# Row pitch and start of the split input tiles, and the order of the last weight pieces of an expert

### Which function is being tuned?

```python
def swiglu(t, wg, wu, wd):
    return (jax.nn.silu(t @ wg) * (t @ wu)) @ wd

def moe_swiglu(h, router, wg, wu, wd):
    ...
    for e in range(N_EXPERTS):
        out = out + combine[:, e:e + 1].astype(t.dtype) * swiglu(t, wg[e], wu[e], wd[e])

def ffn_sublayer(h, shift, scale, gate, w_in, w_out, g, b):
    y = swiglu_2(modulate(h, shift, scale), w_in, w_out)
    return layer_norm_2(ALPHA_2 * h + FFN_RES * gate * y, g, b)
```

### What does the change do?

The tiles UH and UL keep their size but are read and written through two views that begin 48 elements (192 bytes) into the tile. The stages of the first block up to the dense feed-forward use rows of 320 elements (1280 bytes), with the meta tokens at the start of the row; the mixture and the second block use rows of 512 elements (2048 bytes), which begin with the first of the 256 tokens. All row pitches are thus multiples of 256 bytes. MIXH and MIXL get rows of 320. FREE, a small tile that lies ahead of the hidden tiles, grows from 4 to 16 elements. In the mixture VectorE takes the usual order of weight pieces at the last two down steps of every expert.

```diff
@@ constants
+U_ROW, U_AT = 320, 48
...
@@ tiles
         H = sb("H", [P, KC, TALL])
-        UH = sb("UH", [P, KC, TALL], F32R)
-        UL = sb("UL", [P, KC, TALL], F32R)
+        UHF = sb("UH", [P, KC * TALL], F32R)
+        ULF = sb("UL", [P, KC * TALL], F32R)
+        UH1, UL1 = [t[:, U_AT:U_AT + KC * U_ROW].rearrange("p (k t) -> p k t", k=KC) for t in (UHF, ULF)]
+        UH2, UL2 = [t[:, U_AT:U_AT + KC * T2].rearrange("p (k t) -> p k t", k=KC) for t in (UHF, ULF)]
...
-        FREE = sb("FREE", [P, 4])
+        FREE = sb("FREE", [P, 16])
...
-                MIXH = sb("MIXH", [P, KC, L1], F32R, sub)
-                MIXL = sb("MIXL", [P, KC, L1], F32R, sub)
+                MIXH = sb("MIXH", [P, KC, U_ROW], F32R, sub)
+                MIXL = sb("MIXL", [P, KC, U_ROW], F32R, sub)
@@ TensorE, experts
-                        pair_step(p, i, s, chunks(UH, c0, n), chunks(UL, c0, n), U_IDX[name] if k == 0 else None)
+                        uh, ul = (chunks(UH1, c0, n), chunks(UL1, c0, n)) if name == "ffn" else (chunks(UH2, 0, n), chunks(UL2, 0, n))
+                        pair_step(p, i, s, uh, ul, U_IDX[name] if k == 0 else None)
@@ TensorE, in_steps
-                        pair_step(p, 0, s, chunks(UH, c0, n), chunks(UL, c0, n), u)
+                        pair_step(p, 0, s, chunks(UH2, c0 - NMETA, n), chunks(UL2, c0 - NMETA, n), u)
@@ TensorE, straight
-            def straight(name, c0, n, u=True, ranges=None, xh=UH, xl=UL):
+            def straight(name, c0, n, u=True, ranges=None, xh=UH1, xl=UL1):
...
-            straight("wo1", NMETA, SEQ, False)
+            straight("wo1", 0, SEQ, False, None, UH2, UL2)
@@ VectorE, low_u (the ScalarE writers of UH change in the same way)
-                    dve.tensor_tensor(UL[:, c, c0:c0 + n], full, UH[:, c, c0:c0 + n].bitcast(F32),
+                    uh, ul = (UH2[:, c, 0:n], UL2[:, c, 0:n]) if name in ("moe", "fb1") else (UH1[:, c, c0:c0 + n], UL1[:, c, c0:c0 + n])
+                    dve.tensor_tensor(ul, full, uh.bitcast(F32),
                                       ALU.subtract).then_inc(s_ul, 1)
@@ VectorE, experts
-                    closing = moe and isinstance(i, int) and i == N_EXP - 1
+                    closing = moe
...
                         if m < KC - 2 or closing:
                             ahead(p, i, s, (0,))
                         elif m == KC - 1:
                             ahead(p, i, s - 1, (0,))
```

More of the change, by code:

```diff
@@ L587, in build @@
                 a.valuesof = lambda it, grp, nt, col: VS1[0:nt, col:col + HD]
-                a.u0 = 0
+                a.uh, a.ul = UH1, UL1
             else:
@@ L603, in build @@
                     a.valuesof = lambda it, grp, nt, col: QKV[0:nt, 10 + grp, col:col + HD]
-                a.u0 = NMETA
+                a.uh, a.ul = UH2, UL2
             a.sink = name != "na"
@@ L1253, in _ @@
                         groups = [(PS[4 * (s % 2) + 2 * m + b][:, 0:n],
-                                   [(k * 256 + m * P, UH[:, 4 * b + k, c0:c0 + n], UL[:, 4 * b + k, c0:c0 + n])
+                                   [(k * 256 + m * P, UH1[:, 4 * b + k, c0:c0 + n], UL1[:, 4 * b + k, c0:c0 + n])
                                     for k in range(KCV)], True, True) for m in range(2)]
@@ L1356, in make @@
                     act.wait_ge(s_ln, LN_BASE[ln] + c + 1)
-                    act.activation(UH[:, c, c0:c0 + n], H[:, c, c0:c0 + n], ACT.Copy).then_inc(s_uh, 1)
+                    act.activation(UH2[:, c, 0:n] if name == "moe" else UH1[:, c, c0:c0 + n], H[:, c, c0:c0 + n], ACT.Copy).then_inc(s_uh, 1)
                 return 1, make
@@ L1363, in make @@
                     act.wait_ge(s_um, UM_IDX[name] * KC + c + 1)
-                    act.activation(UH[:, c, c0:c0 + n], TMP[:, c % 4, 0:n], ACT.Copy).then_inc(s_uh, 1)
+                    act.activation(UH2[:, c, 0:n], TMP[:, c % 4, 0:n], ACT.Copy).then_inc(s_uh, 1)
                 return 2, make
@@ L1397, in beside_moe @@
                     act.wait_ge(s_um, UM_IDX["fa0"] * KC + c + 1)
-                    act.activation(UH[:, c, L1:TALL], TMP[:, c % 4, 0:CTX], ACT.Copy).then_inc(s_uh, 1)
+                    act.activation(UH2[:, c, SEQ:T2], TMP[:, c % 4, 0:CTX], ACT.Copy).then_inc(s_uh, 1)
             def experts(name, n):
@@ L1492, in pair @@
                     act.wait_ge(s_ot, a.it0 + it + 1)
-                    act.activation(UH[:, bass.ds(it, 1), a.u0 + a.lo:a.u0 + a.hi].rearrange("p a t -> p (a t)"),
+                    act.activation(a.uh[:, bass.ds(it, 1), a.lo:a.hi].rearrange("p a t -> p (a t)"),
                                    PS[7][:, a.lo:a.hi], ACT.Copy).then_inc(s_ath, 1)
@@ L1539, in _ @@
                     act.wait_ge(s_ln, LN_BASE[f"cv{i}"] + c + 1)
-                    act.activation(UH[:, 4 + c, c0:c0 + n], CONV[:, c, c0:c0 + n], ACT.Copy).then_inc(s_mixh, 1)
+                    act.activation(UH1[:, 4 + c, c0:c0 + n], CONV[:, c, c0:c0 + n], ACT.Copy).then_inc(s_mixh, 1)
                 p = ph[f"proj{i}"]
@@ L1577, in half_norm @@
                     act.wait_ge(s_hva, hn.base(c + 1))
-                    act.activation(UH[:, c, cols], TMP[:, 2 + c % 2, hn.t], ACT.Identity,
+                    act.activation(UH2[:, c, hn.t], TMP[:, 2 + c % 2, hn.t], ACT.Identity,
                                    bias=AB[:, hn.table, hn.half, 1, c:c + 1]).then_inc(s_uh, 1)
@@ L1738, in beside_moe @@
                     dve.wait_ge(s_uh, KC * U_IDX["fa0"] + c + 1)
-                    dve.tensor_tensor(UL[:, c, L1:TALL], TMP[:, c % 4, 0:CTX], UH[:, c, L1:TALL].bitcast(F32),
+                    dve.tensor_tensor(UL2[:, c, SEQ:T2], TMP[:, c % 4, 0:CTX], UH2[:, c, SEQ:T2].bitcast(F32),
                                       ALU.subtract).then_inc(s_ul, 1)
@@ L1865, in pair @@
                     dve.wait_ge(s_ath, a.it0 + it + 1)
-                    uu = slice(a.u0 + a.lo, a.u0 + a.hi)
-                    dve.tensor_tensor(UL[:, bass.ds(it, 1), uu].rearrange("p a t -> p (a t)"),
+                    uu = slice(a.lo, a.hi)
+                    dve.tensor_tensor(a.ul[:, bass.ds(it, 1), uu].rearrange("p a t -> p (a t)"),
                                       PS[7][:, a.lo:a.hi],
-                                      UH[:, bass.ds(it, 1), uu].rearrange("p a t -> p (a t)").bitcast(F32),
+                                      a.uh[:, bass.ds(it, 1), uu].rearrange("p a t -> p (a t)").bitcast(F32),
                                       ALU.subtract).then_inc(s_atl, 1)
@@ L1923, in _ @@
                     dve.wait_ge(s_mixh, (KCV + KC) * i + c + 1)
-                    dve.tensor_tensor(UL[:, 4 + c, c0:c0 + n], CONV[:, c, c0:c0 + n],
-                                      UH[:, 4 + c, c0:c0 + n].bitcast(F32), ALU.subtract).then_inc(s_mixl, 1)
+                    dve.tensor_tensor(UL1[:, 4 + c, c0:c0 + n], CONV[:, c, c0:c0 + n],
+                                      UH1[:, 4 + c, c0:c0 + n].bitcast(F32), ALU.subtract).then_inc(s_mixl, 1)
                 p = ph[f"proj{i}"]
@@ L2007, in half_norm @@
                         dve.wait_ge(s_uh, hn.u + u + 1)
-                        dve.scalar_tensor_tensor(UL[:, u, cols], TMP[:, 2 + u % 2, hn.t], AB[:, hn.table, hn.half, 1, u:u + 1],
-                                                 UH[:, u, cols].bitcast(F32), ALU.add, ALU.subtract).then_inc(s_ul, 1)
+                        dve.scalar_tensor_tensor(UL2[:, u, hn.t], TMP[:, 2 + u % 2, hn.t], AB[:, hn.table, hn.half, 1, u:u + 1],
+                                                 UH2[:, u, hn.t].bitcast(F32), ALU.add, ALU.subtract).then_inc(s_ul, 1)
                         u += 1
```

### What does the profiler show before the change?

One profiled execution on the slowest core, in us unless ns is written; L12 is line 12 of the kernel. 1 busy time (PEld: TensorE's weight loads), 2 busy tenths in 40 slices (PEclk: granted clock), 3 DMA queues, 4 the chain that ended last, 5 costly groups with the idle time before them and its releaser, 6 DMA issues.

```text
span 3588.0 us, 60908 instructions
## 1 busy us (share of the span) xinstructions
PE 3327.9 (93%) x23454; PEld 3010.1 (84%) x23454; DVE 1924.4 (54%) x3108; ACT 1500.7 (42%) x2548; POOL 568.8 (16%) x671
## 2 busy tenths in 40 slices
PE   7789998879999999999999999999999999988898
PEld 7679997669888898999988896699888988975898
DVE  6855559444444444566533653575336733565554
ACT  4335443343444444444422444554224522344444
POOL 3500008400000000022000241242002400130000
PEclk9779998689999999999999999999999999989999
DMA  5314544337677777655332451144324432340253
GB/s 215 125 47 139 177 154 156 92 122 263 254 272 274 260 255 264 220 186 178 135 118 76 169 179 44 50 141 147 106 80 168 169 100 94 114 153 1 102 186 100
DMA packets 101300, 545.87 MB, mean 152 GB/s; under 512 B 16577, under 2 KB 28993, under 8 KB 52330
## 3 DMA queue, kind: packets, MB, share of 16 engines
q1 hardware_dynamic: 84624, 454.93, 36.2%
q0 software_dynamic: 13568, 84.91, 7.1%
q10 hardware_dynamic: 2842, 2.34, 0.2%
HBM read 540.48 MB, written 11.04 MB: 154 GB/s over the span
## 4 chain that ended last, share of the span: by engine, by line
PE 83%; DVE 10%; ACT 4%; issue 2%; POOL 1%; DMA 0%; ACTq 0%; DVEq 0%; SPq 0%; POOLq 0%
PE PS L1008 24%; PE PS L1010 24%; PE PS L1009 24%; PE PS L1197 3%; DVE WL L1665 3%; DVE CONV L1892 3%; PE PS L1176 2%; PE PS L1047 2%; PE PS L1186 1%; ACT WH L1327 1%; POOL TMP L920 1%; PE PS L1151 1%; PE PS L1216 0%; DVE TMP L2003 0%; DVE RSTD L1682 0%
## 5 line engine op out<-in xcount | busy, mean ns | idle before, releaser
L1665 DVE TENSOR_TENSOR WL<-RAW,WH 128x1024 fp32r<-128x1024 f32 (+2 forms) x952 | 1075.3, 1133 | 994.1 <-ACT WH L1327 991.6
L1008 PE MATMUL PS<-UH,WH 128*128 128x256 f32 (+2 forms) x4800 | 1468.4, 306 | 118.4 <-issue 25.8
L1009 PE MATMUL PS<-UL,WH 128*128 128x256 f32 (+2 forms) x4800 | 1461.6, 304 | 0.0
L1010 PE MATMUL PS<-UH,WL 128*128 128x256 f32 (+2 forms) x4800 | 1459.0, 304 | 0.0
L1327 ACT ACTIVATE WH<-RAW 128x1024 fp32r<-128x1024 f32 (+2 forms) x952 | 913.6, 963 | 1094.6 <-PE PS L1010 1063.1
L1008 PEld LDWEIGHTS PS<-UH,WH 128*128 128x128 f32 x4800 | 928.2, 193 | 179.7 <-issue 129.4
L1010 PEld LDWEIGHTS PS<-UH,WL 128*128 128x128 f32 x4800 | 928.6, 193 | 31.2
L1009 PEld LDWEIGHTS PS<-UL,WH 128*128 128x128 f32 x4800 | 925.4, 193 | 32.4
L1008 PE MATMUL PS<-HIDH,WH 128*128 128x256 f32 (+2 forms) x1848 | 553.5, 300 | 0.0
L1009 PE MATMUL PS<-HIDL,WH 128*128 128x256 f32 (+2 forms) x1848 | 549.3, 297 | 0.0
L1010 PE MATMUL PS<-HIDH,WL 128*128 128x256 f32 (+2 forms) x1848 | 549.2, 297 | 0.0
(11 more groups left out here) (192 smaller groups left out, 2766.3 us busy)
## 6 DMA issues: line engine op xcount, KB each, us to landing
RAW<-in_w_gu SPq DMA_DIRECT2D x222, 1024.0 KB, 5.0
RAW<-in_w_dn SPq DMA_DIRECT2D x168, 704.0 KB, 4.1
MRAW<-in_w_mod POOLq DMA_DIRECT2D x36, 1024.0 KB, 5.3
TMP<-in_w_mod POOLq DMA_DIRECT2D x36, 1024.0 KB, 5.4
RAW<-in_w_in SPq DMA_DIRECT2D x30, 1024.0 KB, 5.4
RAW<-in_w_na SPq DMA_DIRECT2D x20, 1024.0 KB, 4.9
RAW<-in_w_o SPq DMA_DIRECT2D x12, 1024.0 KB, 5.0
RAW<-in_w_proj SPq DMA_DIRECT2D x8, 1024.0 KB, 5.0
```

The source lines that it names most:

```text
L1008: pe.matmul(ps, wh, mh, start=opens and x == 0, stop=False)
L1009: pe.matmul(ps, wh, ml, start=False, stop=False)
L1010: last = pe.matmul(ps, wl, mh, start=False, stop=closes and x == len(terms) - 1)
L1665: dve.tensor_tensor(WL[slot][:, 0:hi - lo], RAW[:, s % RAW_SLOTS, lo:hi], WH[slot][:, 0:hi - lo].bitcast(F32), ALU.subtract).then_inc(s_lo, 1)
```

### How fast was the old version?

| | |
|---|---|
| time, median of 3 runs (lowest, highest) | 3591.27 us (3587.92, 3592.32) |
| profiled execution: time, span | 3589.69 us, 3588.0 us |
| mean granted TensorE clock | 0.949 of full |
| TensorE matmul busy | 3327.9 us, 93% |
| VectorE, ScalarE, GpSimd busy | 1924.4 us (54%), 1500.7 us (42%), 568.8 us (16%) |
| chain of waits, by engine | TensorE 83%, VectorE 10%, ScalarE 4%, issue 2% |
| matmuls that read UH or UL / HIDH or HIDL | 14400 / 5544 |
| of the latter, 512 wide | 792 |

### What was predicted before the run?

TensorE, busy 93% of the span, was taken to bound the kernel. The terms summed as 3591 - 2 - 5 - 7 + 2 = 3579 us, shaded to 3582 us, range 3558 to 3597 us.

### Did it help?

Change in run time: -1.1%.

The kernel took 3548.39 us (3538.86 to 3561.73, 4 runs) against 3590.74 us (3587.92 to 3592.32, 4 runs): ratio 0.9886, 95% interval 0.9853 to 0.9918. It is 42 us faster, and its runs spread more than those of before. The granted clock of TensorE did not do it: it was 0.949 of full in the profile before and 0.947 after, and the run of the changed kernel that had 0.949 took 3538.86 us.

The account below looks back on a forecast made before the run.

Parts of the forecast that it names:

- One phase alone therefore seems to buy little.: 512-wide matmuls: HIDH's chunks, all at one phase, take 234 ns each, no faster than UH's with changing phase, 232 ns.
- The term for UH: 14,400 matmuls on UH: one phase for all chunks saves 0 to 1 ns each, 7 us in the middle.
- The term for HIDH: Wider FREE moves HIDH's start: 264 x 3 wide matmuls save 2 us, some 4,750 narrower ones 5 us.
- The order of the weight pieces: Ends of looped experts: VectorE's order doesn't make TensorE's 4.26 us pause, so changing it counts 0.
- a later eviction: Last two down steps of an expert: counted 0, loss up to 1 us an expert; the sum adds 2 us.
- the loop's end makes it: Looped experts: the loop's end causes the 4.26 us TensorE pause; where the loop is left it is 0.7 us.
- The way to the other side: UH's one phase is 1 ns worse than its former mean on 14,400 matmuls: 3600 us; slower by over 0.2%, 0.16.

### Why was the prediction wrong?

It forecast 3582 us (3558 to 3597) and the kernel took 3548: the direction was right, the size was a fifth of the true one. That the start chosen for UH was a fast one had no part in its working, so on UH even the direction was luck.

**The main cause, which it did not have.** How closely 256-wide matmuls follow each other depends on the distance in address, modulo 256 bytes, between the rows that TensorE streams and the weight block that it loads meanwhile. The change brought this distance to 192 almost everywhere: in the mean 113.8 ns a matmul on HIDH and 114.3 ns on UH, instead of 117.8 and 118.2. The proof is in two runs of the changed kernel. With the weight tiles (and H, which these matmuls do not read) moved by 64 bytes it took 3612 instead of 3548 us and the matmuls came every 119 ns; with weights and moving tiles moved by the same 64 bytes it took 3547 us, with 114.6 ns on UH and 113.5 ns on HIDH.

**"One phase alone therefore seems to buy little."** The step that failed. The prediction concluded it from HIDH, whose chunks had one phase (the same place within 256 bytes) and were no faster than those of UH, which had several. The observation was right, and one phase at any place is indeed not enough: with UH's rows starting 64 bytes into the tile instead of 192 the kernel took 3572 us. But that the value of the phase matters little doesn't follow: HIDH's one phase, distance 160, was a slow one. The comparison was made on 512-wide matmuls alone, 231.7 ns against 234.3 in the mean of the trace, where the distances 64, 128, 160 and 192 give 229.0, 232.4 to 233.3, 234.3 and 233.3 ns: the distance that is best at 256 columns is among the slower ones at 512. The widths that matter here, 256 with 13,700 matmuls against 512 with 3,000, answer differently. At 256 columns the same comparison, 117.8 ns on HIDH against 118.2 on UH, would not have shown the fast distance either, since no tile lay at it as a whole. UH had every fourth chunk at 192, and on those the matmuls took 118.7 ns in the mean, against 117.6 to 118.4 ns on the other three: amid other distances 192 was not fast. So a common phase and its value were both needed, as far as these runs show.

**The term for UH, 0 to 1 ns and 7 us.** Mis-sized: 3.9 ns at 256 columns, 29.4 us in the trace, and 2.4 ns at 272 columns, 5.1 us, less 3.7 us given back at 512 columns. Alone the layout of UH took the kernel to 3561 us, 31 us less.

**The term for HIDH, 7 us, of which 2 at 512 columns.** The start was estimated rightly at 32 bytes past a multiple of 64, and its move did pay. It paid 16.8 us in the trace of the whole change, at 256 columns, where 1 ns had been allowed and 4.0 were had, and 0.8 us at 512. Growing FREE, the small tile ahead of HIDH, from 4 to 16 elements gave 11 us by itself (3579 us).

**The order of the weight pieces, 0, with 2 us added for a later eviction.** The 0 was right, and the 2 us did not show: with the new order alone the kernel took 3590.3 us, ratio 1.0002. The pause where a looped expert ends was 4.14 to 4.26 us before and 4.17 to 4.85 with the new order alone, and where the loop is left it was 0.70 us in both. That the loop's end makes it, as the prediction said, fits, but no run removed the loop.

**The way to the other side, a common phase for UH that is worse by 1 ns, and 3600 us.** The mechanism is real, though it did not act in this change. Moving the weights by 64 bytes made it happen for nearly all tiles, and the kernel ran 22 us slower than before the change.

The page "TensorE: Matmul & The Clock Gate" of the Trainium skill (Step-by-step: what each phase is for) says that TensorE has two independent read ports into SBUF, so that loading the next weights takes no read bandwidth from the running matmul. By that, where the weights lie should not matter; against it stand 118.6 to 120 ns at the distances 128 and 0, and 113.3 at 192, with the same instructions, and the measurement decides here. The same page (Back-to-back issue gap) gives N / 2.4 + 2.5 ns as the gap of an isolated matmul at full clock, from which an estimate for 256 columns is 109.2 ns; no stretch that was read here reached it.

Why the address matters isn't settled. That reads of the weights are concerned, and not the writes of ScalarE and VectorE into WH and WL, is made likely by one number: with the weights moved, 98% of all stretches of twelve matmuls in the mixture had a mean of at least 118.2 ns, though the two engines were busy for only about half of the time. No run separates the two outright. Nor did a run test that 256 bytes is the period.

### What carries over to other kernels?

Where TensorE sets the end and every matmul loads its own weights, the addresses of moving tiles relative to weight tiles are worth trying: here 65 us, 1.8% of the time, lay between the best placing tried and the worst, at the same instructions. Give all chunks one phase and try several values of it, at the width that has most of the matmuls. Read the mean distance between starts for each tile and each width; equal matmuls with different distances are the sign. A small tile that grows or shrinks ahead of the large ones moves them all: here 48 bytes more in one of them won 11 us, which an edit made for another purpose could as well win or lose.

### What did the runs show of the hardware?

- Distances between starts of 256-wide matmuls at full clock, as means of stages in which all chunks have the same distance of addresses modulo 256: 192: 113.3 to 113.8 ns in most stages; 64: mostly 117.8; 160: 117.3 to 118.3; 128: 118.6 to 119.8; 0: 120.0. At 272 columns mostly 123.3 to 123.8 ns at distance 192 and 160, and 126.7 at 64 and 128. At 512 columns 64 is the best, 229.0 ns.
- The distance does not fix the rate alone. With the rows of UH at distance 64 and HIDH left at 192, HIDH went from 113.8 to 115.3 ns; with HIDH alone brought to 192 it had 115.9 ns in three stages in which it had 113.4 to 113.5 with the whole change. And in the trace of the changed kernel one whole unrolled expert ran at 117.8 ns, up and down steps alike, and the same expert with all tiles moved by 64 bytes at 113.3. Here are 47 distances of that expert, in 5.53 us, from the timeline after the change:

```profile
1559.38 0.28 PE L1012 MATMUL PS<-UL,WH 128*128 128x256 f32 x1
...
1564.91 0.28 PE L1011 MATMUL PS<-UH,WH 128*128 128x256 f32 x1
```

  An expert has 792 matmuls, so one such expert costs an estimated 3.5 us. What puts a stretch into one or the other isn't known.
- The spread of the runs of one kernel goes with the mean granted clock: the changed kernel took 3538.9 us at 0.949 of full and 3561.7 at 0.945, with the weights moved by 64 bytes 3605.4 at 0.950 and 3618.3 at 0.944, and the kernel before 3585.9 at 0.951 and 3596.9 at 0.947. How much of it is clock and how much are stretches of the kind above, no trace separates.
- At each of the five pauses at the ends of looped experts, in which TensorE stood idle for over 4 us, the granted clock fell to its lower level, 1.2 GHz, together for 24 us before the change and 27 us after.
